# Input projection in two phases, squares taken from the transposed slabs, and fp32 gates for the recurrence

## The chip, the cores and the metric

One Trainium2 chip, all 8 cores. Each core computes 128 of the 1024 output tokens and everything of the past that these need; no core waits for another. The time is that of the slowest core in device microseconds (us), the median of several runs. Engines are called PE (TensorE), DVE (VectorE), ACT (ScalarE), POOL (GpSimd) and SP (SyncE, which here only issues transfers).

## What is computed

One pre-norm layer over x (1024 tokens x 1024 channels), cut to what matters here:

```
h = rmsnorm(x) ; z = h @ w_in                     # q_lat 256, kv_lat 128, k_rope 32, g_mla 512, x_rnn 512, g_rnn 512
q = rmsnorm(q_lat) @ w_q_b ; k, v from rmsnorm(kv_lat) @ w_kv_b ; rope on parts of q and k
y_mla = chunk-causal attention(q, k, v), 8 heads
xr = causal conv of width 4 over x_rnn, per channel
r, i = sigmoid(block-diagonal w_rg_a, w_rg_x @ xr + bias)
a = exp(-8 r softplus(-lru)) ; h_t = a_t h_(t-1) + sqrt(1 - a_t^2) (i_t xr_t)
y = [rmsnorm(y_mla) silu(g_mla), rmsnorm(h) silu(g_rnn)] ; out = rmsnorm(x + y @ w_out)
```

## The kernel before

**Layout.** Each core gets its own 128 tokens as the last of 1024 places, with their past in front of them. Channels are put on partitions: x arrives transposed as 8 slabs `x_raw[:, k, :]` of 128 channels x 1024 tokens, and the projection's weights for the recurrence as 8 pieces `wx_raw[:, k, :]` of 128 x 512. All of it is fp32. Most matmuls run on fp32r (the matmul's faster, less precise reading of four-byte numbers): an operand is split into a high part and the rest (`h_h`, `h_l`; `wx_h`, `wx_l`), and a product is made of three passes, high x high, high x low, low x high. Where both operands stay plain fp32 there is one matmul in the program, which the profile shows as two instructions.

**The order of work is written out by hand**, one list per engine; each engine goes through its list in order and waits on semaphores. The first half of the kernel is this:

- SP issues the loads: weights piece, slab, and from k = 2 on a row tile of x (`x_rows`, the same numbers with tokens on partitions) into a ring of 5 buffers `xst`; then `w_ql`, the gates' weights `gw_raw` (4 loads of 64-column blocks), the latents' weights `wl_raw`, and the 4 MB of `w_gate`.
- ACT makes `h_h` (`input_hi`) and squares each row tile with a sum per token (`square_rows`). DVE makes `h_l` (`input_lo`), POOL splits `wx_raw`.
- PE projects `x_rnn` as 4 channel tiles c of 128 channels x 1024 tokens (two PSUM banks each). `x_most` takes three and a half of them along with the slabs, that is 7 halves x 3 passes x 8 slabs; the last half needs bank 7, which first serves `spread_rstd`, and comes behind in `x_rest`. The norm's factor 1/rms per token is the same for all channels, and `spread_rstd` multiplies ones by diagonal matrices so that it stands in all 128 partitions (`rstd_bc`).
- The projection is then normalised into `xpad`: tiles 0 and 1 by DVE from PSUM, tiles 2 and 3 copied out by ACT (`copy_x`) and multiplied by POOL. The convolution is a first tap on ACT and three on DVE. The result is split for the gates' matmuls (`conv_hi` on ACT, `conv_lo` on POOL for tiles 0 and 1 and on DVE for 2 and 3) and goes through `rnn_gates(c)` on PE: 3 passes x 2 halves x 2 gates. ACT makes tanh and the two exponentials (`decays`), DVE `gate_input` and `reset`.
- Between the gates PE computes the latents of the 8 token tiles (`kv_latents(t)`, 16 matmuls each). DVE sums them (`sum_latents`), ACT squares them (`square_latents`), and when all 8 are squared POOL works through a list: the scale of the latents, rope of the keys, `kst`, rope of the queries, `qst`. PE transposes `qst` and can then begin `scores(0)`. In the meantime it has `own_gates` (fp32, 16 matmuls in pieces), the query projection and transposes.

The second half is the attention over 8 heads in an interleaved order, the output projection and the final norm; it hardly changes.

```
                load(x_raw[:, k, :], a["xT"][k], slab_in[k])
...
            if k >= 2:
                rows(k - 2)
...
        pool.wait_ge(xsq_done, NT)
        rstd(rstd_x[:, :], ssq_x[:, :], NT, D, rstdx_ready)
```

Of the kernel before, what the change touches and what calls it, by code (L numbers as in the profile page):

```python
# [20 lines left out]
P = 128  # L21
# [75 lines left out]
def build(nc, a, out):  # L97
# [39 lines left out]
    ssq_x, rstd_x, minus_half = new("ssq_x", [P, NT]), new("rstd_x", [P, NT]), new("minus_half", [P, NT])  # L137
    rstd_h, rstd_l = new("rstd_h", [P, NT], F32R), new("rstd_l", [P, NT])
# [15 lines left out]
    def column(name, i=0):  # L154
# [19 lines left out]
    ra, ig, wq, wkT, wv = packed(B, B + 32 * KB, ("ra", [P, NC, SEQ], F32), ("ig", [P, SEQ], F32),  # L174
                                 ("wq", [P, 2, H * QK], F32), ("wkT", [P, NC, KVR], F32), ("wv", [P, H * VD], F32))
    gT, yr, hsq = packed(B + 20 * KB, B + 26 * KB, ("gT", [P, NC, P], F32), ("yr", [P, NC, P], F32), ("hsq", [P, NC, P], F32))
    hsum, = packed(B + 30 * KB, B + 32 * KB, ("hsum", [P, P], F32))
    unused_o = ig

    C = region(8)  # L180
    xst = packed(C, C + 8 * KB, ("xst0", [P, D], F32), ("xst1", [P, D], F32))
    xr_h, xr_l = packed(C, C + 8 * KB, ("xr_h", [P, SEQ], F32R), ("xr_l", [P, SEQ], F32R))
    pth2, ptl2, o_sb, yn, ymn = packed(C, C + 8 * KB, ("pth2", [P, HALF], F32R), ("ptl2", [P, HALF], F32R),
                                        ("o_sb", [P, 2, P], F32), ("yn", [P, P], F32), ("ymn", [P, P], F32))
# [117 lines left out]
    def _(sync):  # L302
# [993 lines left out]
```

## Time and profile before

| | |
|---|---|
| median of 3 runs | 178.91 us (178.57 to 179.18) |
| the profiled execution | 178.16 us, its span 176.4 us on the slowest core (174.2 to 176.4 over the cores) |
| busy PE, PEld | 154.7 us (88%), 127.2 us (72%) |
| busy DVE, ACT, POOL | 115.4, 95.7, 106.6 us |
| read from HBM | 23.57 MB |

The span runs from a core's first instruction to its last; the 1.76 us between span and time lie outside of it. PE is the matmuls, PEld the loads of the stationary operand beside them. A busy PE isn't one at its peak: the clock that is granted to it varies, and the profile gives it as a share of 2.4 GHz.

### The profile page before, as it was taken

Reading aid. Unit: us, or ns where it says so; the run is one execution under the profiler, and the core shown is the slowest. Engines: PE = TensorE matmul, PEld = TensorE weight load, DVE = VectorE, ACT = ScalarE, POOL = GpSimd, SP = SyncE. Lnnn points to the kernel's source line nnn. Section 1 sums busy time; section 2 is a strip of 40 time slices with the busy share of each in tenths; the row PEclk is TensorE's granted clock in tenths of the full one; section 3 lists DMA queues with packets and bytes.
Section 4 is the critical chain, followed back from the end, with each engine's and each line's share of the span. In section 5 each row is a group of like instructions: output and inputs, shape, how many; then the busy total and the mean of one; then the engine's idle time right before and its main releaser. Section 6 shows DMA issues by size and latency. Waiting matters only on the chain.

```text
span 176.4 us, 2253 instructions; the slowest of 8 cores (174.2 to 176.4 us)
## 1 busy us (share of the span) xinstructions
PE 154.7 (88%) x802; PEld 127.2 (72%) x802; DVE 115.4 (65%) x163; ACT 95.7 (54%) x152; POOL 106.6 (60%) x106
## 2 busy tenths in 40 slices
PE   7499999998699499699999993399999999899950
PEld 6488888886588399598985470356799999798740
DVE  0342322284779999998636579567978686747761
ACT  3426625762180707649996694074776769652031
POOL 3396417505699299600036999981481999999620
PEclk9879999999999969999999999579999999999998
DMA  4799999999999920000000000000199870000002
GB/s 125 227 284 347 333 335 323 358 306 233 181 330 338 349 99 0 0 2 4 0 0 0 2 4 0 0 0 0 27 294 288 278 304 2 4 2 0 0 2 119
DMA packets 10315, 24.23 MB, mean 137 GB/s; under 512 B 1856, under 2 KB 4160, under 8 KB 10304
## 3 DMA queue, kind: packets, MB, share of 16 engines
q1 hardware_dynamic: 10160, 24.07, 43.5%
q8 instruction: 6, 0.10, 0.2%
q10 hardware_dynamic: 144, 0.03, 0.1%
q14 instruction: 5, 0.04, 0.1%
HBM read 23.57 MB, written 0.52 MB: 137 GB/s over the span
## 4 chain that ended last, share of the span: by engine, by line
PE 40%; POOL 23%; DMA 12%; SPq 12%; issue 6%; DVE 3%; ACT 2%; POOLq 0%; DVEq 0%; ACTq 0%
SPq L304 12%; PE ps L542 8%; DMA xst<-x_rows 8%; PE ps L569 6%; PE ps L455 6%; PE ps L619 5%; PE ps L428 5%; DMA gw_raw<-w_rg_x 4%; PE ps L554 4%; PE ps L490 3%; POOL xpad L1146 3%; POOL xr_l L1150 3%; POOL wl L1110 2%; POOL rstd L1121 2%; POOL rope_a L1130 2%
## 5 line engine op out<-in xcount | busy, mean ns | idle before, releaser
L905 DVE SCALAR_TENSOR_TENSOR h_l<-x_raw,par,h_h 128x1024 fp32r<-128x1024 f32 (+1 forms) x9 | 10.9, 1215 | 21.0 <-ACT h_h L672 21.0
L455 PE MATMUL ps<-wl,h_h 128*128 128x320 f32 x64 | 18.5, 362 | 2.3 <-ACT xpad L681 2.3
L354 PE MATMUL ps<-h_h,wx_l 128*128 128x512 f32 x64 | 18.6, 404 | 0.0
L919 DVE SCALAR_TENSOR_TENSOR xr<-xpad,par,xr 128x1024 f32<-128x1024 f32 x8 | 17.9, 2236 | 0.7 <-ACT xr L690 0.5
L672 ACT ACTIVATE h_h<-x_raw,par 128x1024 fp32r<-128x1024 f32 (+2 forms) x10 | 9.8, 981 | 15.6 <-DMA x_raw<-xT 15.6
L354 PE MATMUL ps<-h_l,wx_h 128*128 128x512 f32 x64 | 17.6, 390 | 0.0
L966 DVE TENSOR_TENSOR ptl<-ps,pth 128x256 fp32r<-128x256 f32 x32 | 11.9, 416 | 7.6 <-ACT pth L761 7.5
L354 PE MATMUL ps<-h_h,wx_h 128*128 128x512 f32 x57 | 15.9, 390 | 0.0
L490 PE MATMUL ps<-w_gate,h_own 128*128 128x512 f32 x32 | 15.8, 629 | 0.0
L1108 POOL TENSOR_SCALAR wx_h<-wx_raw 128x512 fp32r<-128x512 f32 x8 | 6.2, 781 | 15.5 <-DMA wx_raw<-w_x 15.4
L455 PE MATMUL ps<-wl,h_l 128*128 128x160 f32 x64 | 14.8, 252 | 0.0
L455 PEld LDWEIGHTS ps<-wl,h_h 128*128 128x128 f32 x64 | 12.6, 201 | 2.8 <-issue 2.7
L354 PEld LDWEIGHTS ps<-h_h,wx_l 128*128 128x128 f32 x64 | 12.5, 197 | 2.5
L354 PEld LDWEIGHTS ps<-h_l,wx_h 128*128 128x128 f32 x64 | 12.0, 188 | 2.5
L455 PEld LDWEIGHTS ps<-wl,h_l 128*128 128x128 f32 x64 | 12.7, 204 | 0.2
L761 ACT ACTIVATE pth<-ps 128x512 fp32r<-128x512 f32 x16 | 9.6, 600 | 5.0 <-PE ps L554 4.8
L354 PEld LDWEIGHTS ps<-h_h,wx_h 128*128 128x128 f32 x57 | 10.7, 188 | 2.2
L960 DVE TENSOR_REDUCE nmax<-ps 128x1 f32<-128x1024 f32 x8 | 9.8, 1224 | 3.7 <-PE ps L542 3.7
L1119 POOL TENSOR_TENSOR rstd<-rstd_x_sq,ssq_kv 128x4 f32<-128x4 f32 x2 | 0.9, 440 | 18.4 <-ACT unused_sq L719 18.4
L1110 POOL TENSOR_TENSOR wx_l<-wx_raw,wx_h 128x512 fp32r<-128x512 f32 x8 | 11.2, 1397 | 0.7
L754 ACT ACTIVATE probs<-ps,nmax 128x1024 f32<-128x1024 f32 x8 | 8.9, 1112 | 3.8 <-DVE nmax L960 3.8
L676 ACT ACTIVATE xst<-xst 128x1024 f32<-128x1024 f32 x8 | 8.5, 1063 | 4.2 <-DMA xst<-x_rows 4.1
(211 smaller groups left out, 429.9 us busy)
## 6 DMA issues: line engine op xcount, KB each, us to landing
xst<-x_rows SPq DMA_DIRECT2D x8, 512.0 KB, 16.2
w_gate<-w_gate SPq DMA_DIRECT2D x2, 2048.0 KB, 15.2
w_out<-w_out SPq DMA_DIRECT2D x2, 2048.0 KB, 14.9
x_raw<-xT SPq DMA_DIRECT2D x7, 512.0 KB, 12.5
wx_raw<-w_x SPq DMA_DIRECT2D x8, 256.0 KB, 11.0
w_ql<-w_ql SPq DMA_DIRECT2D x1, 1024.0 KB, 19.4
wq<-w_q SPq DMA_DIRECT2D x1, 768.0 KB, 6.3
wl_raw<-w_lat SPq DMA_DIRECT2D x1, 640.0 KB, 8.4
```

What stands on the lines that cost most here:

```text
L304: sync.dma_start(dst, src).then_inc(s, 16)
L354: mm = pe.matmul(ps[:, b + half, :], l[:, k, P * c:P * c + P], r[:, k, HALF * half:HALF * half + HALF], start=(first and n == 0), stop=last)
L455: mm = pe.matmul(ps[:, kv_bank(t), 0:n], l, r, start=(k == 0 and i == 0), stop=(k == KD - 1 and i == 1))
L490: mm = pe.matmul(ps[:, 4 + half, :], h_own[:, k, :], w_gate[:, k, HALF * half:HALF * half + HALF], start=(k == 0), stop=(k == KD - 1))
L542: mm = pe.matmul(ps[:, b + half, :], l, r[:, HALF * half:HALF * half + HALF], start=(i == 0), stop=(i == 3))
L569: mm = pe.matmul(ps[:, 4, 0:2 * P], l[:, j, :], r[:, c], start=(j == 0 and m == 0), stop=(j == NT - 1 and m == 2))
L672: act.activation(h_h[:, k, c], x_raw[:, k, c], ACT.Copy, scale=column("g_in", k)).then_inc(h_hi, 1)
L905: dve.scalar_tensor_tensor(h_l[:, k, c], x_raw[:, k, c], column("g_in", k), f32(h_h[:, k, c]), ALU.mult, ALU.subtract).then_inc(h_lo, 1)
L919: after(dve.scalar_tensor_tensor(y, xpad[c][:, k:k + SEQ], column("conv_w", k * NC + c), y, ALU.mult, ALU.add))
L960: dve.tensor_reduce(nmax[:, n:n + 1], pair(score_bank(n)), AX.X, ALU.max, negate=True).then_inc(max_ready, 1)
L966: dve.tensor_tensor(ptl[v % 3][:, c], ps[:, 2 + v % 2, c], f32(pth[v % 3][:, c]), ALU.subtract).then_inc(pt_lo, 1)
L1110: pool.tensor_tensor(lo, raw, f32(hi), ALU.subtract).then_inc(lo_sem, 1)
```

## The change

1. **No row tiles.** The 8 loads of `x_rows` (4 MB) and their ring go. ACT squares each slab (`square_slab`), slab 0 into SBUF and the others into PSUM pairs 4 and 6 in turn; DVE adds them up (`add_squares`), in front of the same slab's `input_lo`; PE sums over partitions (`sum_squares`, 8 matmuls with one column); DVE adds eps (`spread_diagonals`), POOL takes the power -1/2, DVE makes plain fp32 diagonals.
2. **Two phases of the projection.** Weight columns 0 to 255 (`EARLY`) come with the slabs, the others (`LATE`) in two loads behind them. `x_early` makes channel tiles 0 and 1, `x_late(2)` and `x_late(3)` one tile each. POOL splits the halves apart, and waits after late piece 3 for the sum of squares. `spread_rstd` is in `x_late(2)` behind slab 2.
3. **All four tiles are normalised by DVE from PSUM**; `copy_x` and POOL's `normalise_x` go.
4. **The gates read plain fp32** (`gw_raw`, `xr`); `conv_hi`, `conv_lo` and the split of `gw_raw` go.
5. **New orders** on PE, ACT and DVE, and other places in SBUF (`ra`, `ig`, `wo_h`) that leave what they are read by as it was.

```diff
         for k in range(KD):
-            load(wx_raw[:, k, :], a["w_x"][k], wx_in[k])
+            load(wx_raw[:, k, EARLY], a["w_x"][k][:, EARLY], wx_in[k])
...
-            if k >= 2:
-                rows(k - 2)
+        for i in range(2):
+            ks = slice(4 * i, 4 * i + 4)
+            load(wx_raw[:, ks, LATE], a["w_x"][ks, :, LATE].rearrange("k p n -> p k n"), wx_rest_in[i])
...
+        def x_late(c):
+            if c == NC - 1:
+                pe.wait_ge(bc_copied, 2)
+            for k in range(KD):
+                pe.wait_ge(wx_rest_lo, k + 1)
                 for n in (0, 2, 1):
+                    mm = x_pass(k, c, 2 * c, n, (0, 1), k == 0, k == KD - 1 and n == 1)
+                if c == 2 and k == 2:
+                    spread_rstd()
             mm.then_inc(x_ready, 1)
...
         def rnn_gates(c):
             if c == 0:
-                pe.wait_ge(gw_lo, 1)
-                pe.wait_ge(normed_dve, 2)
-            pe.wait_ge(xr_lo, c + 1)
+                pe.wait_ge(rg_in, 64)
+                pe.wait_ge(normed, 2)
+            pe.wait_ge(conv_done, c + 1)
...
-                for n, (l, r) in enumerate(passes(gw_h, gw_l, xr_h, xr_l)):
-                    for half in range(2):
+                for half in range(2):
+                    mm = pe.matmul(ps[:, 2 * g + half, :], gw_raw[:, g, c, :], xr[c][:, HALF * half:HALF * half + HALF],
+                                   start=True, stop=True)
...
         warm_up()
-        x_most()
-        x_rest()
+        x_early()
+        sum_squares()
+        x_late(2)
+        rnn_gates(0)
+        x_late(3)
         query_latents()
-        kv_latents(0)
-        for c in range(NC):
-            rnn_gates(c)
-            for t in range(2 * c + 1, min(2 * c + 3, NT)):
-                kv_latents(t)
-            if c == 1:
-                transpose_query_latents()
+        rnn_gates(1)
+        for t in range(0, 4):
+            kv_latents(t)
+        transpose_query_latents()
+        rnn_gates(2)
+        for t in range(4, NT):
+            kv_latents(t)
+        rnn_gates(3)
...
+        def square_slab(k):
+            if k >= 3:
+                act.wait_ge(xsq_added, k - 2)
+            act.activation(squares[:, :] if k == 0 else pair(4 + 2 * (k % 2)), x_raw[:, k, :], ACT.Square).then_inc(xsq_done, 1)
...
         first_tap(0)
         first_tap(1)
         first_tap(2)
-        conv_hi(0)
-        copy_x(3)
-        square_queries()
-        first_tap(3)
         for c in range(NC):
-            if c + 1 < NC:
-                conv_hi(c + 1)
             gate_tanhs(c)
...
+        def add_squares(k):
+
+            dve.wait_ge(xsq_done, k + 1)
+            if k >= 2:
+                dve.wait_ge(xsq_added, k - 1)
+            dve.tensor_tensor(squares[:, :], pair(4 + 2 * (k % 2)), squares[:, :], ALU.add).then_inc(xsq_added, 1)
...
         for k in range(KD):
+            if k >= 1:
+                add_squares(k)
+            else:
+                dve.wait_ge(xsq_done, 1)
             input_lo(k)
...
+        spread_diagonals()
+        normalise_x(0)
+        normalise_x(1)
         convolve(0)
         convolve(1)
+        normalise_x(2)
+        convolve(2)
+        gate_input(0)
+        reset(0)
+        normalise_x(3)
+        convolve(3)
+        gate_input(1)
         sum_latents(0)
...
+        for k in range(KD):
+            pool.wait_ge(wx_rest_in[k // 4], 16)
+            split(wx_h[:, k, LATE], wx_l[:, k, LATE], wx_raw[:, k, LATE], wx_rest_hi, k + 1, wx_rest_lo)
+            if k == 3:
+                pool.wait_ge(ssq_copied, 1)
+                pool.tensor_tensor(rstd_x[:, :], rstd_x[:, :], minus_half[:, :], ALU.pow).then_inc(rstdx_ready, 1)
         pool.wait_ge(lat_in, 16)
         split(wl[:, :, 0:LAT], wl[:, :, LAT:], wl_raw[:, :, LAT:], wl_hi, 1, wl_lo)
```

On DVE `reset(3)` now stands ahead of the scaling of the latents (`latf`), and on ACT `square_latents` of tiles 4 to 7 ahead of `gate_tanhs(3)`.

## Rows read from the trace of the kernel before

**Rows 1.** The page's slices, 40 of 4.41 us, tenths busy and GB/s.

```profile
PE   7499999998699499699999993399999999899950
GB/s 125 227 284 347 333 335 323 358 306 233 181 330 338 349 99 0 0 2 4 0 0 0 2 4 0 0 0 0 27 294 288 278 304 2 4 2 0 0 2 119
```

**Rows 2.** The chain that ended last: start us, us, what.

```profile
81.11 2.83 PE ps L428 x12
...
90.85 2.08 PE ps L455 x16
...
93.95 0.69 POOL rstd L1119
...
102.91 1.32 POOL rope_a L1129
```

**Rows 3.** PE in order of time: start us, us, instructions, idle before and releaser.

```profile
11.82 1.75 PE L354 MATMUL ps<-h_l,wx_h 128*128 128x512 f32 x7
13.41 1.75 PE L354 MATMUL ps<-h_h,wx_h 128*128 128x512 f32 x7
...
55.60 3.62 PE L437 MATMUL ps<-w_ql,h_own 128*128 128x256 f32 x16
61.51 0.39 PE L455 MATMUL ps<-wl,h_h 128*128 128x320 f32 x1 [2.28 <-ACT xpad L681]
...
73.69 0.73 PE L428 MATMUL ps<-xr_h,gw_h 128*128 128x512 f32 x2 [1.41 <-POOL xr_l L1150]
...
97.05 3.60 PE L490 MATMUL ps<-w_gate,h_own 128*128 128x512 f32 x8
...
112.92 1.94 PE L525 MATMUL ps<-const,qst 128*98 128x128 f32 x8 [5.37 <-POOL qst L1140]
...
116.96 1.03 PE L542 MATMUL ps<-latT_h,qabs_h 128*128 128x512 f32 x2
```

**Rows 4.** Three stretches: us, PE, PEld, DVE, ACT, POOL busy (instructions), PEclk, DMA, GB/s.

```profile
8.00:10.00 2.00, 2.00 (x7) 1.71 (x7) 0.88 (x2) 0.53 (x3) 1.14 (x2) 0.50 1.04 347
...
61.50:65.00 3.50, 3.49 (x16) 3.50 (x17) 3.46 (x2) 0.23 (x2) 3.50 (x2) 0.57 0.38 145
...
113.00:117.00 4.00, 4.00 (x13) 2.65 (x13) 3.09 (x1) 2.08 (x3) 3.25 (x3) 0.55 0.00 0
```

**Rows 5.** ACT, DVE and POOL in order of time, up to 44 us.

```profile
7.68 0.72 ACT L672 ACTIVATE h_h<-x_raw,par 128x512 fp32r<-128x512 f32 x1 [0.33 <-DMA x_raw<-xT]
...
13.47 1.15 ACT L672 ACTIVATE h_h<-x_raw,par 128x1024 fp32r<-128x1024 f32 x1 [2.35 <-DMA x_raw<-xT]
14.72 1.06 ACT L676 ACTIVATE xst<-xst 128x1024 f32<-128x1024 f32 x1
...
14.65 1.29 DVE L905 SCALAR_TENSOR_TENSOR h_l<-x_raw,par,h_h 128x1024 fp32r<-128x1024 f32 x1 [1.78 <-ACT h_h L672]
...
36.99 1.23 DVE L1006 TENSOR_TENSOR h_own<-h_h,h_l 128x1024 f32<-128x1024 f32 x1
...
41.27 0.16 DVE L899 TENSOR_SCALAR sp<-sp 128x4 f32<-128x4 f32 x1
...
41.94 1.66 POOL L1114 TENSOR_TENSOR rstd_x<-rstd_x,minus_half 128x8 f32<-128x8 f32 x1
```

**Rows 6.** POOL and DVE where they meet.

```profile
49.70 1.27 POOL L1108 TENSOR_SCALAR wl<-wl_raw 128x1280 fp32r<-128x1280 f32 x1
51.05 2.96 POOL L1110 TENSOR_TENSOR wl<-wl_raw,wl 128x1280 fp32r<-128x1280 f32 x1
...
60.53 2.36 POOL L1150 TENSOR_TENSOR xr_l<-xr,xr_h 128x1024 fp32r<-128x1024 f32 x1 [3.57 <-ACT xr_h L699]
...
109.95 2.27 POOL L1139 TENSOR_SCALAR qst<-qst 128x256 fp32r<-128x256 f32 x1
...
50.14 1.21 DVE L912 TENSOR_TENSOR xpad<-ps,rstd_bc 128x1024 f32<-128x1024 f32 x1
...
60.59 3.38 DVE L919 SCALAR_TENSOR_TENSOR xr<-xpad,par,xr 128x1024 f32<-128x1024 f32 x1
```

More of the change, by code:

```diff
@@ L361, in warm_up, with x_early @@
             for _ in range(7):
-                pe.matmul(ps[:, 7, 0:P], ones[:, :], ones[:, :], start=True, stop=True)
-        def x_most():
-            tiles = [(c, (0, 1)) for c in range(NC - 1)] + [(NC - 1, (0,))]
+                pe.matmul(ps[:, 3, 0:P], ones[:, :], ones[:, :], start=True, stop=True)
+        def x_early():
+            tiles = (0, 1)
             pe.wait_ge(wx_hi, 1)
@@ L402, in spread_rstd @@
-        def spread_rstd(half):
-            pe.wait_ge(diag_ready, 2 * half + 2)
-            if half == 1:
-                pe.wait_ge(bc_copied, 1)
-            for i, diag in enumerate((diag_h, diag_l)):
-                mm = pe.matmul(ps[:, 7, :], ones_r[:, :], diag[:, 4 * half:4 * half + 4, :], start=(i == 0), stop=(i == 1))
-            mm.then_inc(bc_ready, 1)
-        def x_rest():
-            pe.wait_ge(bc_copied, 2)
-            for k in range(KD):
-                for n in (0, 2, 1):
-                    mm = x_pass(k, NC - 1, 6, n, (1,), k == 0, k == KD - 1 and n == 1)
+                for c in tiles:
+                    mm = x_pass(k, c, 2 * c, 1, (0, 1), False, k == KD - 1)
+                    if k == KD - 1:
+                        mm.then_inc(x_ready, 1)
@@ new lines, in sum_squares, with spread_rstd @@
+        def sum_squares():
+            pe.wait_ge(xsq_added, KD - 1)
+            for t in range(NT):
+                mm = pe.matmul(ps[:, 6, t:t + 1], squares[:, P * t:P * t + P], ones[:, 0:1], start=True, stop=True)
+            mm.then_inc(ssq_ready, 1)
+        def spread_rstd():
+            for half in range(2):
+                pe.wait_ge(diag_ready, half + 1)
+                pe.matmul(ps[:, 6 + half, :], ones[:, :], diag[:, 4 * half:4 * half + 4, :], start=True, stop=True).then_inc(bc_ready, 1)
@@ L790, in _ @@
                 act.activation(sp[:, 2, :], sp[:, 1, :], ACT.Exp, scale=-1.0).then_inc(sp_exp, 1)
-            if k >= 2:
-                square_rows(k - 2)
-        for t in range(KD - 2, NT):
-            square_rows(t)
+            square_slab(k)
         for half in range(2):
             act.wait_ge(bc_ready, half + 1)
-            act.activation(rstd_bc[:, HALF * half:HALF * half + HALF], ps[:, 7, :], ACT.Copy).then_inc(bc_copied, 1)
-        copy_x(2)
+            act.activation(rstd_bc[:, HALF * half:HALF * half + HALF], ps[:, 6 + half, :], ACT.Copy, scale=float(D)).then_inc(bc_copied, 1)
         first_tap(0)
@@ L811, in _ @@
                 decays(c)
+            if c == 0:
+                first_tap(3)
+                square_queries()
             if c == 1:
+                for t in range(0, 4):
+                    square_latents(t)
                 copy_query_latents()
-            for t in ((), (0, 1), (2, 3), (4, 5, 6))[c]:
-                square_latents(t)
-        square_latents(NT - 1)
+            if c == 2:
+                for t in range(4, NT):
+                    square_latents(t)
         decays(NC - 1)
```

196 lines of the change are left out of this document (66 added, 130 removed).

## The prediction

> **What bounds the kernel now.** I read the page's slices first. PE is at nine tenths nearly everywhere and never idle for long, while the DMA engines move 280 to 360 GB/s for the first thirteen slices, about 57 us, and then nothing [rows 1]. So I ask of each stretch: is PE short of work, or is the work itself the time? The chain of waits answers for the middle: from 50 us to 113 us it runs through PE's latents and gates, enters POOL at 93.95 us, once the last latents are summed and squared, and stays there until `qst` is ready [rows 2]. In the order of time the reader sees PE's holes: 2.28 us ahead of the first latents, 1.41 us ahead of the second gates, 5.37 us ahead of the transposes of `qst` [rows 3]. The third view is the granted clock: 0.57 in the 3.5 us behind the first of these holes and 0.55 in the 4 us behind the last, where full speed is 1.0 (2.4 GHz) and 0.5 is 1.2 GHz [rows 4]. Behind `scores(0)` at 116.96 us [rows 3] the order is the same before and after, and its weights' load is issued by a semaphore of that part, so it all moves with `scores(0)`. The question is then when the 8 latents are ready (PE ends them at 90.85 + 2.08 = 92.93 us [rows 2]), how long POOL's list takes from there, and in what state PE's clock is at its end.
>
> **Prices.** A split matmul of 512 columns follows the one before it by (13.41 - 11.82) / 7 = 0.227 us [rows 3]. A token tile of latents (16 matmuls) costs 2.08 us, one `rnn_gates` 2.83 us for 12 [rows 2]. Plain fp32: 8 instructions of 512 columns took 3.60 us, ends included [rows 3], so about 0.43 us each; a new `rnn_gates` is 4 matmuls, 8 instructions, 3.5 us. Full-width ops (1024 columns): DVE about 1.2 us [rows 5, 6], ACT 1.15 and 1.06 us [rows 5], POOL with two operands 2.36 us [rows 6], so a piece of 256 columns about 0.6 us plus 0.4 us for its copy (not in the trace at this width; a quarter of the wider one and a small overhead).
>
> **POOL and DVE shut each other out.** In [rows 6] DVE's three-operand op began at 60.59 us, beside a POOL op from 60.53 to 62.89, and took 3.38 us: 2.30 us of waiting and 1.1 of its own. The DVE op at 50.14 us that reads PSUM and one SBUF operand took 1.21 us although POOL worked on `wl` all through it. So `input_lo` and the taps collide with POOL, and the new `normalise_x` does not. The Trainium skill (SBUF — State Buffer, "Who interferes with whom") words this as a lock: a DVE op with two SBUF inputs and a GpSimd op that reads SBUF exclude each other for a whole instruction, one with a single SBUF input goes free. The trace agrees in both rows; the rule speaks against the new place of the `wl` split, and for `add_squares`, which reads one operand from PSUM.
>
> **Step 1, the first phase.** The row tiles go (4 MB, 12 us of DMA at 340 GB/s). A slab with its early weights is 0.655 MB, 1.9 us. Nothing runs at that pace, since four rates meet: ACT 1.15 + 1.06 = 2.2 us per slab, DVE 1.2 + 1.2 = 2.4 us, plus up to 0.6 us behind a POOL op, say 2.6; PE 12 x 0.227 = 2.72 us. PE is the slowest, barely. It starts late, though: DVE now waits for the square of slab 0 ahead of `input_lo(0)`, and behind that wait stand all the low parts that PE needs. The third piece of slab 0 came at 7.68 us [rows 5]; with 128 KB less ahead of it about 7.5, square done 9.1, `h_l` 10.6. From there PE needs 0.9 + 7 x 2.72 = 20.0 us: 30.6. The clock was 0.50 at 8 to 10 us [rows 4] after similar gaps; I add 1.1 us (0 to 2): `x_early` ends at 31.7. `sum_squares`: 16 instructions bound by their weight loads, between 0.1 and 0.2 us each; 1.6, as most small matmuls here follow at 0.1: 33.3.
>
> **Step 2, the factor and the second phase.** `x_late(2)` is 48 x 0.227 = 10.9 us and the spreading 4 x 0.43 = 1.7 us in it: 45.9. The spreading is due after 3 slabs, at 37.4. DVE: low part 7 at 14.0 + 6 x 2.6 = 29.6, `h_own` and the softplus as before (36.99 to 41.43, 4.4 us [rows 5]) 34.0, copy 0.2, POOL's power 1.7 [rows 5], two diagonals of 0.7 each (half of a full-width op) 37.4. On time, with nothing to spare. POOL holds late pieces 4 to 7 behind its wait for the sum: 36.0 to 40.5, PE needs the fifth at 40.5, the others later: covered. Then `wl`, 1.3 + 3.0 us [rows 6], 40.5 to 44.8. DVE: factor spread 39.1, ACT's copy 39.7, two normalisations 42.1, and the first taps meet POOL's 3 us on `wl`: I let them wait until 44.8, then 3 x 1.2, `conv_done(0)` at 48.5. PE stands from 45.9 to 48.5: **2.6 us of a new stall** (0 if the two don't meet, 4 if they alternate), and as behind the hole of 2.28 us the clock falls: at 0.57 for 3.5 us it costs 3.5 x 0.43 = 1.5 us (0 if it doesn't fall). Gates(0) 3.5, `x_late(3)` 10.9: 48.5 + 3.5 + 10.9 + 1.5 = 64.4, against 55.60 before [rows 3] with no gates done.
>
> **Step 3, the latents.** Queries 3.5, gates(1) 3.5, four tiles 8.3, transposes 0.2, gates(2) 3.5, four tiles 8.3: 64.4 + 27.3 = 91.7 us against 92.93. The rest waits for nothing by this count: DVE's taps for tile 3 end about 70.5 and gates(3) stands last; `first_tap(2)` on ACT, which holds up the tanhs of gates(0), is covered by `x_late(3)`. The old holes of 2.28 and 1.41 us with the low clock (5.2 us), and one of four gates that moves behind the latents (2.8), pay for a projection that ends 5.3 us later apart from its gates, and 3 x 0.7 us of dearer gates, up to half a microsecond of rounding. **Front moved: -1.2 us.**
>
> **Step 4, POOL's list.** It starts 1.2 us earlier and is the same instructions. At 109.95 us one of them took 2.27 us, where the copy of a quarter's width has about 0.4 [rows 6], as DVE's scan stood in its way. ACT and with it DVE's scans come about 2 us later than before (gates(3) and its tanhs now lie behind the latents), so POOL's last ops run ahead of that scan: between 0 and -1.9 us; I take half, **-0.9 us**. `qst` at about 110.8 us, and the queries' rope, at 102.91 before [rows 2], isn't held up: its input is there at about 100.3.
>
> **Step 5, PE at the end of the list.** PE has gates(3), 3.5 us, in what was its hole of 5.37 us. So the hole shrinks to 5.37 - 3.5 - 0.9 = 1.0 us, and I take it that the clock stays up: at 0.55 the 4.0 us from 112.92 to 116.96 had 2.7 us of work at full speed. **-1.3 us.** If it falls, 0.
>
> **Sum.** -1.2 - 0.9 - 1.3 = -3.4 us, against the profile's own 178.16: 174.8. The median lies 0.75 us above that execution: **175.5 us**.
>
> **Rivals.**
> A, the forecast (0.45): 175.5, its own range 174 to 177.3.
> B, no new stall (0.25): POOL is done with `wl` before the taps want it, or the clock stays up. For it: everything that POOL has to do there is short and the loads come 12 us earlier. Against: late pieces 4 to 7 are kept back until the sum is there. It gives back 1.5 to 4.1 us: 171.4 to 174, middle 172.8. PE's hole at the end then stays covered, as both fronts move together.
> C, DVE is the late one at the hand-over (0.12): `scan(1)` and `latn_l`, 2 us later, push the first row maximum, and a fallen clock takes the 1.3 us back: 175.5 + 1.9 + 1.3 = 178.7, no change. Against: neither op is needed for `scores(0)`, and a little delay of the maximum is covered by the matmuls behind it.
> D, slower (0.18): the feeding of the first phase. Low parts now stand behind the sums of squares on one engine and on ACT's second op. If both DVE ops meet POOL ops each time, a slab costs 2.4 + 2 x 0.6 = 3.6 us, not 2.72, `input_lo(7)` ends at 14.0 + 6 x 3.6 = 35.6, 6 us late, and the factor, the spreading and the gates all 6 us behind: 181.5. It decides from 3.15 us per slab (3.4 / 6 = 0.57 above my 2.6). For it: the rates lie within 12% of each other. Against: the op that reads PSUM went free.
>
> **How the numbers follow.** Less than 0.3% can't be told from no change here. Range: B's 171.4 at the low end; at the high end up to 179.3, which takes C in and leaves out D. 171.4 to 179.3 leaves out about 2 in 10. Faster by over 0.3% (below 178.4): A, B and a little of C, 0.73. Same: C's rest, 0.09. Slower: D, 0.18.
>
> **What would show it.** The last slab's matmuls end at 31 to 32 us; PE waits 2 to 3 us for DVE's taps at about 46 and runs on a clock near 0.57 after it; the last latents end at 91 to 92; a hole of about 1 us ahead of `qst`; `scores(0)` at 113.5. DVE above 3 us per slab up to 30 us would show D; no wait at 46 us would show B. The number is wrong above all if one of the two clock terms goes the other way.

## The result: slower, 181.14 us against 179.05 us

Median of four executions each, on one chip: before 179.05 us (178.57 to 179.18), after **181.14 us** (180.93 to 182.16), ratio 1.0133, 95% interval 1.009 to 1.0177. The change made the kernel slower. The forecast was 175.5 us, and the time lies outside the predicted range of 171.4 to 179.3. Executions in which one die ran at a lower clock, or which took over 1.5% longer than the fastest of the same kernel, are left out of the figures below; that leaves two of b1 and e1, three of b2, d1 and e3, and five of a1 and a3, and the profiles of a1 and d1 are of such an execution.

The page of the kernel after, its slices (40 of 4.48 us) and its chain, core 1, against [rows 1, 2] (the last line is each engine's share of the chain of waits; q is an engine's sequencer):

```profile
PE   7597999999769999999999999993999989799960
...
PEclk9999999999978999999999999999699999999998
...
GB/s 92 217 323 308 318 344 226 286 293 321 139 0 4 0 0 129 164 0 7 0 0 0 0 0 4 0 0 32 332 298 336 176 0 0 0 4 0 4 0 117
...
PE 66%; DVE 17%; DMA 5%; ACT 5%; issue 2%; SPq 2%; POOL 0%; POOLq 0%; DVEq 0%; ACTq 0%
```

The first run of loads now ends some 49 us into the span. PE has two new weak places, at the slices of 45 to 54 us and of 121 to 125 us, each with a lower clock in it or behind it. And POOL, 23% of the chain before, is gone from it; DVE has 17%. In the order of time on PE of the same core, against [rows 3]:

```profile
32.91 1.84 PE L388 MATMUL ps<-ones,squares 128*128 128x1 f32 x16
...
38.85 2.26 PE L394 MATMUL ps<-diag,ones 128*128 128x512 f32 x4
...
51.05 5.37 PE L416 MATMUL ps<-xr,gw_raw 128*128 128x512 f32 x8 [3.10 <-DVE xr L911]
...
94.18 3.60 PE L416 MATMUL ps<-xr,gw_raw 128*128 128x512 f32 x8
...
112.25 1.04 PE L513 MATMUL ps<-const,qst 128*98 128x128 f32 x8
113.13 1.88 PE L478 MATMUL ps<-w_gate,h_own 128*128 128x512 f32 x4
114.49 0.97 PE L530 MATMUL ps<-latT_h,qabs_h 128*128 128x512 f32 x2
...
125.16 0.66 PE L542 MATMUL ps<-const,probs 128*128 128x128 f32 x4 [3.02 <-ACT probs L732]
```

The hole of 5.37 us ahead of `qst` [rows 3] is gone: PE comes to those transposes without a wait. In its place stand 3.10 us ahead of `rnn_gates(0)` and 3.02 us ahead of the first transposes of `probs`. The clock falls behind both:

```profile
51.00:56.40 5.40, 5.35 (x9) 2.36 (x10) 4.80 (x4) 0.49 (x1) 0.00 (x0) 0.68 0.00 0
...
125.00:130.00 5.00, 4.84 (x18) 3.98 (x19) 5.00 (x5) 3.17 (x6) 3.71 (x2) 0.66 1.00 318
```

(Each line has the window's length, the busy time of PE, PEld, DVE, ACT and POOL, and third from the end the granted clock: 0.68 and 0.66.) On core 4 the same hole of 3.02 us stands ahead of `probs`, and no fall follows it:

```profile
125.00:130.00 5.00, 5.00 (x29) 4.25 (x29) 5.00 (x7) 3.15 (x5) 4.04 (x2) 1.00 1.00 345
```

Core 1 is the slowest of eight. Behind the first hole the eight instructions of `rnn_gates(0)` took 5.37 us on two cores and 3.67 us on the other six, so that one fall costs 1.7 us and only where it happens. The fall behind the second hole came on six cores: these took 47.9 us from the first transposes of `probs` to PE's last instruction, and cores 4 and 7, where the clock stayed at 1.00, took 44.6. For comparisons between kernels I therefore take the **median over the eight cores** of when PE (or DVE) reaches a mark, from the profiled execution:

```
start of, us             before   after   b1     e3     e2     c1     e1     e4
rnn_gates(0)              63.7    50.6   59.8   57.6   58.4   47.5   60.0   57.9
end of last latents       92.1    92.3   88.3   87.4   89.0   89.1   88.5   88.5
PE transposes qn          99.6   103.3   95.8   98.4  100.0  100.1   96.0   99.5
DVE scale_input(0)       101.8   105.5   98.0  100.6  102.2  100.3   96.2   99.7
PE transposes qst        112.1   110.2  108.3  105.3  106.9  107.6  106.6  107.0
scores(0)                116.1   112.4  112.5  107.6  109.1  109.9  108.8  109.3
first row maximum (DVE)  118.8   119.4  115.1  114.6  116.1  112.3  111.2  111.7
first probs transposes   123.9   123.1  120.2  118.2  119.8  117.4  116.3  116.8
end of last PE instr.    168.9   170.6  164.8  165.9  167.3  162.8  160.5  162.2
```

(The columns b1 to e4 are experiments below; rows that begin with "end" give an end, all others a start.) `scores(0)` begins 3.7 us earlier than before. The first row maximum, which needs only `scores(0)` and DVE, is 0.65 us later: between the two lay 2.7 us, now 7.0. DVE's and ACT's order of time there, core 1:

```profile
104.30 0.20 ACT L793 ACTIVATE sp<-ones 128x1 f32<-128x1 f32 x1
105.98 0.60 ACT L713 ACTIVATE qnT<-ps 128x512 f32<-128x512 f32 x1 [1.48 <-PE ps L466]
106.47 2.00 ACT L726 ACTIVATE mh<-mh 128x1024 f32<-128x1024 f32 x2
...
107.56 1.44 DVE L937 TENSOR_TENSOR xr<-mh,xr 128x1024 f32<-128x1024 f32 x1 [3.78 <-ACT mh L726]
109.03 2.37 DVE L942 TENSOR_TENSOR_SCAN mh<-ra,xr 128x1024 f32<-128x1024 f32 x1
...
115.08 3.28 DVE L942 TENSOR_TENSOR_SCAN mh<-ra,xr 128x1024 f32<-128x1024 f32 x1
118.29 3.31 DVE L1038 TENSOR_TENSOR latn_l<-latf,latn_h 128x1024 fp32r<-128x1024 f32 x1
121.53 2.34 DVE L946 TENSOR_REDUCE nmax<-ps 128x1 f32<-128x1024 f32 x2
...
112.87 7.66 POOL L1128 TENSOR_TENSOR xr<-mh,xr 128x1024 f32<-128x1024 f32 x2
```

ACT's roots (L726) stand in its order behind the copy of the transposed queries, and that waits for PE's transposes of `qn`. These stand behind all gates and all latents in both kernels, and PE comes to them 3.7 us later (99.6 to 103.3): `rnn_gates(3)` moved behind the latents, so the latents are in time and what stands behind both is not. Everything from the roots on is 3.6 us later (`scale_input(0)` 101.8 to 105.5). From there to the row maximum DVE has a list without a gap, 14.0 us long on every core, and its second scan and `latn_l` meet POOL's two `scale_input`: 3.28 and 3.31 us, where the same instructions take 2.28 and 1.22 us in c1 below.

### The profile page after: what moved, and what is told of

Its sections match the earlier page's. It is cut to its first block, busy times and chain, and to the rows that moved or that the text cites. A ratio compares the mean times of both kernels' runs of the same rounds, so it can differ in the third digit from the quotient of the medians.

```text
span 179.2 us, 2240 instructions; the slowest of 8 cores (174.1 to 179.2 us)
## 1 busy us (share of the span) xinstructions
PE 160.4 (89%) x800; PEld 124.1 (69%) x800; DVE 117.1 (65%) x167; ACT 88.5 (49%) x138; POOL 98.6 (55%) x115
## 4 chain that ended last, share of the span: by engine, by line
PE 66%; DVE 17%; DMA 5%; ACT 5%; issue 2%; SPq 2%; POOL 0%; POOLq 0%; DVEq 0%; ACTq 0%
PE ps L345 17%; PE ps L443 9%; PE ps L416 9%; PE ps L530 7%; PE ps L607 6%; DMA x_raw<-xT 5%; PE ps L557 5%; PE ps L542 3%; DVE mh L942 3%; DVE xr L910 3%; PE ps L478 3%; DVE ymn L967 2%; PE ps L425 2%; DVE latn_l L1038 2%; SPq L301 2%
## 5 line engine op out<-in xcount | busy, mean ns | idle before, releaser
L345 PE MATMUL ps<-h_l,wx_h 128*128 128x512 f32 x64 | 18.9, 397 | 1.5 <-DVE h_l L878 1.5
L416 PE MATMUL ps<-xr,gw_raw 128*128 128x512 f32 x32 | 16.2, 653 | 3.1 <-DVE xr L911 3.1
L345 PE MATMUL ps<-h_h,wx_h 128*128 128x512 f32 x60 | 18.3, 405 | 0.0
L443 PE MATMUL ps<-wl,h_h 128*128 128x320 f32 x64 | 17.4, 354 | 0.0
L1090 POOL TENSOR_SCALAR wx_h<-wx_raw 128x256 fp32r<-128x256 f32 x16 | 10.1, 632 | 13.0 <-DMA wx_raw<-w_x 13.0
L910 DVE SCALAR_TENSOR_TENSOR xr<-xpad,par,xr 128x1024 f32<-128x1024 f32 x8 | 12.9, 1608 | 2.9 <-ACT xr L676 2.8
L676 ACT ACTIVATE xr<-xpad,par 128x1024 f32<-128x1024 f32 x4 | 4.9, 1240 | 19.0 <-DVE xpad L903 19.0
L1092 POOL TENSOR_TENSOR wx_l<-wx_raw,wx_h 128x256 fp32r<-128x256 f32 x16 | 13.0, 810 | 1.3
L416 PEld LDWEIGHTS ps<-xr,gw_raw 128*128 128x128 f32 x32 | 6.5, 208 | 10.4 <-issue 10.3
L542 PE MATMUL ps<-const,probs 128*128 128x128 f32 x64 | 10.1, 283 | 3.0 <-ACT probs L732 3.0
```

What stands on the lines that cost most here:

```text
L345: mm = pe.matmul(ps[:, b + half, :], l[:, k, P * c:P * c + P], r[:, k, HALF * half:HALF * half + HALF], start=(first and n == 0), stop=last)
L416: mm = pe.matmul(ps[:, 2 * g + half, :], gw_raw[:, g, c, :], xr[c][:, HALF * half:HALF * half + HALF], start=True, stop=True)
L443: mm = pe.matmul(ps[:, kv_bank(t), 0:n], l, r, start=(k == 0 and i == 0), stop=(k == KD - 1 and i == 1))
L542: mm = pe.transpose(ps[:, 2 + v % 2, P * (2 * i + hh):P * (2 * i + hh) + P], probs[:, (2 * g + hh) % 4, P * j:P * j + P], ident)
L910: after(dve.scalar_tensor_tensor(y, xpad[c][:, k:k + SEQ], column("conv_w", k * NC + c), y, ALU.mult, ALU.add))
L1090: pool.tensor_scalar(hi, raw, 1.0, 0.0, ALU.mult, ALU.add).then_inc(hi_sem, 1)
```

## Experiments

Twelve kernels ran, on three chips. The time given is a median, the ratio is to the kernel before on the same chip. "Under the kernel after" is given by the medians and by the ratios where the two differ. First four edits to the kernel after, one each.

**a1: `latn_l` behind the first two row maxima.**

```diff
-        dve.wait_ge(latn_hi, 1)
-        dve.tensor_tensor(latn_l[:, :, :], latf[:, :, :], f32(latn_h[:, :, :]), ALU.subtract).then_inc(latn_lo, 1)
         for step in steps:
             kind = step[0]
             if kind == "O":
+                dve.wait_ge(latn_hi, 1)
+                dve.tensor_tensor(latn_l[:, :, :], latf[:, :, :], f32(latn_h[:, :, :]), ALU.subtract).then_inc(latn_lo, 1)
                 for c in POOL_SCALED:
                     scan(c)
```

> The changed kernel with one DVE op moved: latn_l (3.3 us, needed only by the first probs_latents) stands behind the first two row maxima, no longer ahead of them. Theory H (hand-over): the changed kernel loses at DVE's queue ahead of the first row maximum (121.53 us, with scores(0) begun at 114.49). Then the first maximum starts at about 118.4, right behind scan(1); PE's hole of 3.02 us ahead of the first transposed probabilities and the low clock behind it mostly go; 3 to 4.5 us faster than the changed kernel, 176.7 to 178. Rival F (front): the time is lost up to 94 us (a start held back, 3.1 us of wait for the taps with a low clock behind it) and what comes later only passes it on; then latn_l is merely late elsewhere, under 0.5 us, 181. Rival W: the collisions of POOL's split of w_out with ymn (1.7 and 2.0 us) set the end; then at most 1 us.

Measured: 178.52 us, ratio to before 1.0005 (0.9953 to 1.0058), 1.3 to 1.4% under the kernel after. That is the direction of theory H and less than its 3 to 4.5 us. The first row maximum starts at 117.6 us, and the hole of 3.02 us ahead of `probs` is gone on seven cores of eight (0.8 us on the other).

**a2: ACT's roots ahead of its copy of the transposed queries.**

```diff
-        copy_transposed_queries()
         roots((0, 1))
+        copy_transposed_queries()
```

> The changed kernel with ACT's first two square roots ahead of its copy of the transposed queries, so that they needn't wait for PE to come to that transpose. Theory H: DVE's list from scale_input(0) to the first maximum starts about 2 us earlier (105.5, not 107.56) and with it the maximum; 1.5 to 3 us faster than the changed kernel, 178 to 179.5. Rival F: PE's position sets it, nothing is gained, 181. Rival W: under 0.5 us.

Measured: 177.92 us, 0.9893 (0.9818 to 0.9968), 1.8% (by ratios 2.4%) under the kernel after. DVE's list starts 1.9 us earlier (`scale_input(0)` 103.6), the first row maximum only 0.4 us (119.0), as `latn_l` still meets POOL. PE's order of time, DVE's and POOL's, core 6:

```profile
114.01 1.08 PE L513 MATMUL ps<-const,qst 128*98 128x128 f32 x8 [0.40 <-POOL qst L1122]
...
124.00 0.66 PE L542 MATMUL ps<-const,probs 128*128 128x128 f32 x4
...
114.89 2.28 DVE L942 TENSOR_TENSOR_SCAN mh<-ra,xr 128x1024 f32<-128x1024 f32 x1
117.09 3.36 DVE L1038 TENSOR_TENSOR latn_l<-latf,latn_h 128x1024 fp32r<-128x1024 f32 x1
120.37 2.34 DVE L946 TENSOR_REDUCE nmax<-ps 128x1 f32<-128x1024 f32 x2
...
106.93 1.60 POOL L1113 TENSOR_TENSOR rope_b<-qpe,const 128x256 f32<-128x256 f32 x1
108.60 2.60 POOL L1114 TENSOR_TENSOR rope_b<-rope_b,rope_a 128x256 f32<-128x256 f32 x1
```

PE starts `scores(0)` 2.1 us later (114.55 at the median core), because POOL's rope of the queries now meets DVE's `scale_input(0)` and first scan (1.60 and 2.60 us, where the same two took 0.73 and 0.74 in the kernel after). On this core PE reaches the transposes of `probs` with nothing to wait for, on the others with at most 0.5 us, and in the 5 us behind them the clock stays at 1.00 on all eight. It gained by letting PE come later into a shorter hole.

**a3: POOL's split of `wl` behind the taps of tiles 0 and 1.**

```diff
-        pool.wait_ge(lat_in, 16)
-        split(wl[:, :, 0:LAT], wl[:, :, LAT:], wl_raw[:, :, LAT:], wl_hi, 1, wl_lo)
...
+        pool.wait_ge(conv_done, 2)
+        pool.wait_ge(lat_in, 16)
+        split(wl[:, :, 0:LAT], wl[:, :, LAT:], wl_raw[:, :, LAT:], wl_hi, 1, wl_lo)
```

> The changed kernel with POOL's split of the latents' weights (1.3 + 3.8 us, from 43.4 us) put behind the second convolution, so that it doesn't meet the taps of tile 0. The recorded explanation of the 3.1 us wait ahead of the first gates is POOL's lock: conv_done(0) then comes at about 48.3, the wait shrinks to 0.5 us, and the low clock behind it (8 fp32 instructions in 5.37 us, not 3.43) goes as well: front 4.5 us earlier, 4 to 5 us faster than the changed kernel, 176 to 177. If the taps are slow for another reason: no change, 181. All theories of the later part say that this gain is passed on whole.

Measured: 178.98 us, 0.9958 (0.9903 to 1.0014), 1.2% (by ratios 1.7%) under the kernel after: 2.2 us, half of what was expected. DVE's first two taps and POOL, kernel after (core 1), then a3 (core 7):

```profile
44.38 5.20 DVE L910 SCALAR_TENSOR_TENSOR xr<-xpad,par,xr 128x1024 f32<-128x1024 f32 x2 [0.18 <-ACT xr L676]
...
43.37 1.26 POOL L1090 TENSOR_SCALAR wl<-wl_raw 128x1280 fp32r<-128x1280 f32 x1
44.72 3.77 POOL L1092 TENSOR_TENSOR wl<-wl_raw,wl 128x1280 fp32r<-128x1280 f32 x1
```

```profile
46.05 2.61 DVE L910 SCALAR_TENSOR_TENSOR xr<-xpad,par,xr 128x1024 f32<-128x1024 f32 x2 [0.18 <-ACT xr L676]
...
53.97 1.27 POOL L1090 TENSOR_SCALAR wl<-wl_raw 128x1280 fp32r<-128x1280 f32 x1 [9.37 <-issue]
...
50.12 3.24 PE L416 MATMUL ps<-xr,gw_raw 128*128 128x512 f32 x7 [0.51 <-DVE xr L911]
```

The taps take 2.61 us instead of 5.20, the hole shrinks from 3.10 to 0.51, `rnn_gates(0)` starts 2.2 us earlier (48.4), and behind it the clock stays up on all eight cores (3.67 us for the eight instructions). The hole is 2.4 us shorter at the median core, and the last latents, the first row maximum and PE's last instruction are all 2.3 us earlier. The hole of 3.02 us ahead of `probs` stays on six cores.

**a4: the end of the softplus behind `normalise_x(2)`**, off DVE's way to the factor.

```diff
-        softplus_end()
         spread_diagonals()
...
         normalise_x(2)
+        softplus_end()
```

> The changed kernel with DVE's 4.1 us of small softplus ops moved from ahead of the norm's factor to behind the third normalisation. The factor's way (sum, power, diagonals) starts when PE has the sum, about 1.3 us earlier; so do the taps of tile 0 and POOL's late pieces. Expected under every theory: first gates 1.3 us earlier, 1 to 1.5 us faster than the changed kernel, 179.7 to 180.2. If PE's wait ahead of the gates is set by POOL's split of the latents' weights alone, which starts when the late pieces are done, the same 1.3 us; if that split starts by its load's landing, 0.

Measured: 181.33 us, 1.0139 (1.0096 to 1.0181): nothing. The softplus was not in the way: at the median core it ended at 34.78 us and PE's sum at 34.75, and DVE's next step for the factor starts at 34.97 in a4 and at 35.06 in the kernel after.

**c1: a1, a2 and a3 together.**

> The changed kernel with the three edits that each touch one meeting point: latn_l behind the first two maxima, the two roots ahead of the transposed queries' copy, the latents' weights split behind the second convolution. Theory H (DVE's list at the hand-over, set by the roots and by collisions with POOL, is what made the change slower, on top of a front that gained nothing because of one collision): the gains add in part; scores(0) begins at 110.5 to 111, the first maximum at 113 to 114.5 right behind it, no hole ahead of the transposed probabilities; 174 to 176, faster than the kernel before by 1.5 to 3%. Rival F (only the front counts, the hand-over edits moved a hole by luck): not below the best of the single edits, 177.5 to 178.5.

Measured: **172.15 us**, 0.961 (0.9555 to 0.9666), 5.0% under the kernel after and more than the 174 to 176 expected. Core 6, DVE and PE:

```profile
109.67 2.28 DVE L942 TENSOR_TENSOR_SCAN mh<-ra,xr 128x1024 f32<-128x1024 f32 x1
113.49 1.23 DVE L946 TENSOR_REDUCE nmax<-ps 128x1 f32<-128x1024 f32 x1 [1.54 <-PE ps L530]
115.34 1.22 DVE L946 TENSOR_REDUCE nmax<-ps 128x1 f32<-128x1024 f32 x1 [0.62 <-PE ps L530]
116.48 1.22 DVE L1041 TENSOR_TENSOR latn_l<-latf,latn_h 128x1024 fp32r<-128x1024 f32 x1
...
111.09 0.97 PE L530 MATMUL ps<-latT_h,qabs_h 128*128 128x512 f32 x2
```

Now DVE waits for PE, not PE for DVE, and `latn_l` takes 1.22 us instead of 3.31. The first row maximum comes 7.1 us earlier than in the kernel after.

**d1: `rnn_gates(3)` ahead of the last two latent tiles**, with ACT's squares and DVE's sums moved alike.

```diff
-        for t in range(4, NT):
+        for t in range(4, 6):
             kv_latents(t)
         rnn_gates(3)
+        for t in range(6, NT):
+            kv_latents(t)
```

> The changed kernel with rnn_gates(3) put back between the latents of tiles 5 and 6, its tanhs and DVE's part with it, as the order before had it. Theory H: the roots wait for PE's transpose of the queries, whose place in PE's sum of work is the same, so DVE's list starts as late (105.5 in the middle core); the latents end 3.4 us later (95.7), POOL's list and scores(0) with them (115 to 116), and the hole moves ahead of qst. Not faster than the changed kernel: between -0.5 and +2 us. Rival O (the new order of the gates, with gates(3) behind the latents, is what holds the roots back): DVE's list starts 3 us earlier and the kernel is 2 to 3 us faster, 178 to 179.

Measured: 179.12 us, 0.9979 (0.9901 to 1.0058), 1.1% (by ratios 1.5%) under the kernel after, which I had not expected. In its profile PE's transposes of `qn` stay at 103.7 and `scale_input(0)` at 105.9 us: it is the sum of PE's work ahead of `qn` that times the roots, and not the place of `rnn_gates(3)` in it. The gain looks like that of a2: `scores(0)` comes 3.8 us later (116.2), PE then waits for nothing at the transposes of `probs` on any core, and from there to its last instruction it takes 45.1 us, not 47.9.

**b1: the kernel before with the fp32 gates alone**, no splits of `gw` and `xr`.

```diff
-            pe.wait_ge(xr_lo, c + 1)
+            pe.wait_ge(conv_done, c + 1)
...
-                for n, (l, r) in enumerate(passes(gw_h, gw_l, xr_h, xr_l)):
...
+                    mm = pe.matmul(ps[:, 2 * g + half, :], gw_raw[:, g, c, :], xr[c][:, HALF * half:HALF * half + HALF],
+                                   start=True, stop=True)
```

> The kernel before with only the gates changed: plain fp32 matmuls, without the splits of the gates' weights and of the convolution's result. From the rows of before: PE pays 4 x 0.6 us, 2.4; the holes of 2.28 and 1.41 us and the low clock behind the first (1.5) go, as the 4 us split of the gates' weights and the split of xr no longer stand ahead of POOL's normalisation. Expected: 1.5 to 3 us faster than the kernel before, 176 to 177.5. Rival: fp32 gates themselves cost more than they free, 1 to 2.5 us slower than before, 180 to 181.5; then they would be the cause of the change's loss.

Measured: 175.0 and 175.1 us (two executions), 0.9766 (0.9683 to 0.9849). One part of the change is a clear gain of 4 us, more than expected; what is left of the change therefore costs 6 us. Between the end of the projection and the transposes of `qn`, PE stood for 2.7 us in the kernel before (median core) and stands for none here.

**b2: the kernel before with a1 and a2.**

> The control: the kernel before with the two edits at the hand-over (latn_l behind two maxima, roots ahead of the transposed queries' copy). In the kernel before, DVE had 2.1 us in hand ahead of its first maximum and POOL's list of ropes set the time. Theory H says that the edits repair something that the change broke, so here they give nothing: within 0.5% of the kernel before, 178 to 180. Rival (these are improvements of any version and say nothing of the change): 1.3 to 2.4% faster, as in the changed kernel, 175 to 176.7.

Measured: 174.88 us, 0.975 (0.9688 to 0.9813). This control failed: I had held that these edits repair what the change broke, and they gain as much where nothing was broken, there in part by moving the scans and the queries' rope apart. PE on core 7 of b2:

```profile
105.19 1.08 PE L518 MATMUL ps<-const,kst 128*98 128x128 f32 x8 [1.92 <-POOL kst L1140]
...
110.74 1.04 PE L525 MATMUL ps<-const,qst 128*98 128x128 f32 x8
```

The hole of 5.37 us ahead of `qst` [rows 3] has become one of 1.92 us ahead of `kst`, and `scores(0)` begins at 113.0 instead of 116.1 us. That a1 and a2 help says nothing on its own of where the change lost its time. Three more kernels were made to ask it from the other side.

**e1: the kernel before with fp32 gates, a1 and a2**, and **e2: the kernel after with one swap**:

```diff
         x_late(2)
-        rnn_gates(0)
         x_late(3)
+        rnn_gates(0)
         query_latents()
```

> The kernel before with three edits alone: the fp32 recurrence gates (2.3% faster by themselves), ScalarE's roots ahead of its copy of the transposed queries, and latn_l behind the first two row maxima (2.5% together in the kernel before). It still has the row tiles and the projection in one phase. It stands against the changed kernel with the same hand-over edits and the later wl split, 172.15 us (ratio 0.961 to before). Theory P (the two-phase projection, with all normalisations on DVE and the new PE order, costs time of its own, whatever the hand-over is): the two gains add up, 0.977 x 0.975 = 0.952, 170.5 us, at or below the changed kernel with its edits. Theory Q (the two gains are the same microseconds, as both shorten what stands ahead of scores(0), and the two-phase projection is then worth its place): 0.965 to 0.977, 173 to 175 us, slower than the edited changed kernel by 0.5% or more. Last latents at about 88.3 us either way.

> The changed kernel with one swap in PE's order: rnn_gates(0) behind x_late(3), not ahead of it. PE then has 10.9 us of projection in the place where it stands 3.1 us for DVE's taps. Theory S (the stall at 48 us, with the low clock behind it on some cores, is what the front lost): x_late(3) ends at about 59, gates(0) at 62.5, the last latents at 89 instead of 92.3 (median core), the time 1.5 to 2.5% below the changed kernel, 177 to 178.5 us. Rival L (the stall only moves: gates(0)'s tanhs, decays and DVE's op on the gate input now come 11 us later, and what stood between them, first_tap(3) and the taps of tile 3, holds the latents up; or the later end is set by DVE's list at the hand-over): last latents within 1 us of 92.3, time within 0.5% of 181.

Measured: e1 170.5 and 171.5 us (two executions; before had one on that chip, 180.95, so no interval), and e2 **175.95 us** (175.81 to 176.18). Theory P held for e1, the gains add. Theory S held for e2, at more than its price: every mark from the last latents to the last PE instruction is 3.3 us earlier than in the kernel after, and the time 5.2 us. The 3.3 us are the stall, 2.9 us at the median core, and little else. The other 1.9 us are the slowest core's: by spans, core 1 of the kernel after (179.2) was the only one with both falls of the clock; those with the second alone took 176.9 to 177.4, core 4 with the first alone 175.7, core 7 with neither 174.1. In e2 nothing is left of the first, and the slowest core took 174.0. This split rests on one profiled execution of each.

**e3: the kernel before with fp32 gates and the new order behind the projection** (queries, gates 0 and 1, four latent tiles, gates 2, four tiles, gates 3).

> The kernel before with fp32 gates (175.0 us, 0.977 by themselves) and then the changed kernel's order on PE behind the projection: queries, gates(0), gates(1), four latent tiles, transposes, gates(2), four tiles, gates(3) last; ACT's squares and DVE's list follow it. The projection is as before. Theory O (moving the last gates behind the latents costs time: ACT's last tanhs, decays and roots come later than POOL's list, so scale_input(0) moves from 98 to about 102 us, and DVE's scan(1) and latn_l meet POOL's list and the first row maximum): latents end earlier than 88.3 by 2 to 3 us, yet the time is 1% or more above that of the fp32 gates alone, 177 to 179 us. Rival F (the order is harmless and the front's lateness alone is the loss): the earlier latents carry over, 173 to 175.5 us.

Measured: 175.24 us (174.67 to 175.82, three executions), the same as b1. The number is rival F's; what is seen is one half of theory O. `qst` and `scores(0)` come 3.0 and 5.0 us earlier than in b1, `scale_input(0)` comes 2.6 us later, and the first row maximum gains 0.5 us. DVE, b1 (core 5) and e3 (core 2):

```profile
110.09 3.37 DVE L1049 TENSOR_TENSOR latn_l<-latf,latn_h 128x1024 fp32r<-128x1024 f32 x1 [1.90 <-POOL latn_h L1190]
116.75 1.23 DVE L955 TENSOR_REDUCE nmax<-ps 128x1 f32<-128x1024 f32 x1 [3.28 <-PE ps L541]
```

```profile
112.28 3.31 DVE L1053 TENSOR_TENSOR latn_l<-latf,latn_h 128x1024 fp32r<-128x1024 f32 x1
115.52 2.34 DVE L959 TENSOR_REDUCE nmax<-ps 128x1 f32<-128x1024 f32 x2
```

In b1 DVE waits 3.28 us for PE at the row maximum; in e3 it waits for nobody, and PE's gain ends there. That the move of the last gates makes DVE late is not shown. The same work stands ahead of `qn` in b1 and e3, and PE comes to it 2.6 us later in e3 because it stands for 2.0 us on the way, where b1 stands for none. Core 0 of e3:

```profile
62.03 3.70 PE L427 MATMUL ps<-xr,gw_raw 128*128 128x512 f32 x8 [0.94 <-DVE xr L920]
...
73.27 0.41 PE L454 MATMUL ps<-wl,h_h 128*128 128x320 f32 x1 [1.36 <-DVE zkv L927]
```

With the first two gates side by side, the second waits for its taps and a later latent tile for DVE's sum.

**e4: e2 with a1 and a2**, the change cleared of both troubles.

> The changed kernel with the swap of rnn_gates(0) and x_late(3) (175.95 us by itself) and the two hand-over edits, ScalarE's roots ahead of the copy of the transposed queries and latn_l behind the first two row maxima. It stands against the kernel before with fp32 gates and the same hand-over edits, whose two undisturbed executions took 170.5 and 171.5 us with the last latents at 88.4 and scores(0) at 108.8 us. Theory W (the two-phase projection replaces work that PE did not wait for and adds 16 small matmuls of 1.8 us and a dearer spreading to PE): even cleared of its stall it is no faster than one phase, last latents at 89.0, scores(0) at about 109.5, 171 to 172.5 us. Rival G (the saved 4 MB of loads and the shorter work on ScalarE do pay once both the stall and the hand-over are clear): 168.5 to 170.5 us, below the one-phase kernel.

Measured: 171.56 us (171.34 to 172.09), 0.9542 (0.9455 to 0.9629). Theory W held: no faster than e1. Windows of 8 to 12, 12 to 20 and 44 to 54 us, core 0, e1 and then e4 (the window's length, then PE's busy time and instructions; the clock, DMA share and GB/s last):

```profile
8.00:12.00 4.00, 4.00 (x12) 3.32 (x13) 2.41 (x3) 1.97 (x3) 2.93 (x4) 1.00 0.96 303
12.00:20.00 8.00, 8.00 (x35) 6.51 (x34) 3.42 (x3) 4.60 (x6) 4.39 (x4) 1.00 1.00 337
...
44.00:54.00 10.00, 10.00 (x45) 8.26 (x44) 6.29 (x6) 4.49 (x5) 6.99 (x3) 1.00 1.00 310
```

```profile
8.00:12.00 4.00, 3.15 (x7) 2.05 (x8) 1.49 (x3) 3.34 (x5) 2.00 (x4) 0.56 0.84 285
12.00:20.00 8.00, 8.00 (x30) 6.45 (x29) 7.95 (x7) 7.23 (x8) 5.50 (x9) 0.79 1.00 304
...
44.00:54.00 10.00, 10.00 (x45) 8.28 (x45) 9.81 (x6) 1.15 (x2) 3.85 (x3) 1.00 0.24 95
```

On this core PE is busy all through the projection in both, from 12 us on. The 4 MB that are no longer loaded did not feed anything faster (45 matmuls in the same 10 us at 310 and at 95 GB/s), while the two-phase projection adds 1.84 us of `sum_squares` and a dearer spreading (2.26 us of PE, where the kernel before had 1.46), and its first stretch has 10 instructions fewer by 20 us, with the clock at 0.56 and 0.79. At PE's transposes of `qn` e4 is 3.5 us behind e1 (99.5 and 96.0).

## Why the prediction was wrong

**Where the time went, in one chain of kernels:**

```
before                                                   179.05
+ fp32 gates                                   (b1)      175.0     -4.0
+ new PE order behind the projection           (e3)      175.2     +0.2
+ two phases, slab squares, DVE normalises     (e2)      175.95    +0.7
+ rnn_gates(0) between the two phases          (after)   181.14    +5.2
```

The step from e3 to e2 also moves the queries between the first two gates. These are medians from three chips, on which the kernel before took 179.05, 179.2 and 180.95 us, so a term of 0.2 or 0.7 is no more than "about nothing". The two large ones stand, the 5.2 us with what was said of the slowest core above: 3.3 at the median core.

**Step 1 (31.7 us)**: `sum_squares` begins at 32.9, 1.2 us later than forecast. From the second sum on the slabs keep PE's pace as predicted: DVE began its sums 2.3 to 2.9 us apart. Rival D didn't happen.

**Step 2 (stall 2.6 us, clock 1.5 us)**: the mechanism was right, taps against POOL on `wl`, and a3 shows it. The hole was 3.10 us on core 1 and 2.9 at the median core, and `rnn_gates(0)` began at 50.6, 2.1 us later than forecast. The clock fell on two cores of eight. For the median core the two errors cancel, and its first latents began at 71.6 us, as 64.4 and the queries and one gate (7.1 us) give. For the slowest core they add, and the time is the slowest core's. The stall and its clock were put at 4.1 us. Without them the kernel is 2.2 us faster by a3, which leaves 0.5 us of the hole, and 5.2 us by e2, which leaves none; at the marks of the median core it is 2.3 and 3.3 us. So about 3 us of price are shown, and how much comes on top depends on what else the slowest core meets.

**Steps 3 and 4**: last latents 91.7 forecast, 92.3 measured at the median core, but 94.3 on core 1; transposes of `qst` forecast at 110.8, median 110.2. "Front moved -1.2 us" was +0.2 by medians.

**Step 5 and the sum, where it failed.** `scores(0)` was forecast at 113.5 and came at 112.4 (by medians 3.7 us earlier than before, where 3.4 were forecast), and the hole ahead of it closed altogether. The failing step is the one ahead of all terms: "Behind `scores(0)` at 116.96 us [rows 3] the order is the same before and after", "so it all moves with `scores(0)`". It doesn't; the next instruction behind it is DVE's row maximum, and DVE's list ahead of that hangs on ACT's roots, these on `qnT` in ACT's order, and that on all of PE's work ahead of the transposes of `qn`. I had the 3.5 us of `rnn_gates(3)` in PE's hole as free and wrote that ACT and the scans come "about 2 us later"; they came 3.6 us later, and the 3.7 us gained at `scores(0)` were 0.65 us lost at the maximum. DVE's list from `scale_input(0)` to the maximum takes 14.0 us when it waits for nothing, in the kernel after as in e2 and e3, so even my 2 us would have put the maximum at 117.8 at the median core, 2.4 us behind the 115.4 that the old 118.8 less the forecast 3.4 us gives. At the median core the account against before is: -3.7 us up to `scores(0)`, +4.3 from there to the maximum, +1.0 from the maximum to PE's last instruction, together +1.7 (rounded). That a gain at `scores(0)` ends at DVE's list is seen in e3 too, without the new projection.

**Rival C** was this mechanism, at a chance of 0.12 and 178.7 us. Its second term, a fallen clock ahead of `scores(0)`, did not come: from the transposes of `qst` to `scores(0)` it was 2.2 us, 4.0 before. Its argument against (a delayed maximum is covered by the matmuls behind it) held in part: the first `probs` transposes came 0.8 us earlier than before. But they came behind a hole of 3.02 us with the clock at 0.66 after it on six cores. From them to PE's last instruction these take 47.9 us, where the median before was 45.2, and the two cores without the fall take 44.6. So the fall and what follows from it cost 3.3 us: 1.7 in the 5 us at 0.66, and the rest mostly in two later waits for DVE's `ymn`, 0.87 and 1.19 us, where the two cores have one of 0.4. The hole by itself cost nothing behind it. The forecast had no term for either. The result lies 2.4 us above even C's 178.7; on the core that sets it, the latents alone are 2.6 us later than forecast, with the late start of `rnn_gates(0)` and the fall behind the stall.

**On locks.** The Trainium skill (SBUF — State Buffer, "Who interferes with whom") has DVE's second port shared with GpSimd as an exclusive lock. The trace agrees: taps 5.20 against 2.61 us, `latn_l` 3.31 against 1.22, a scan 3.28 against 2.28, each beside a POOL instruction and away from it, while `add_squares`, with one operand in PSUM, took 1.21 us with POOL at work.

**A reading.** The prediction has the DMA engines at 280 to 360 GB/s for the first thirteen slices. The row has fourteen busy ones, and four of the first thirteen lie below that (125, 227, 233 and 181). No term of the sum rests on it.

That low part 0 could go ahead of the square of slab 0 was not tried: `h_l` lies in the place of `x_raw`, so the slab must be squared before its low part is written.

## To carry to other kernels

An instruction moved from ahead of a mark into the hole behind it brings the mark forward, and nothing that stands behind both: follow the next step behind the mark you forecast (here the row maximum) back on every engine, not only on the one that waited before. A gate placed between two long phases needs its input chain timed to its start; placed behind them the same work waited for nothing, and that one line was worth 3.3 us at the median core and 5.2 us in the time. Removed traffic pays where the trace shows an engine short of data; here PE did the same 45 matmuls in 10 us at 310 and at 95 GB/s.

## What the hardware showed that was not expected

The fall of the clock behind a hole is not the same on all cores: behind the same stall of 2.8 to 3.1 us two of eight cores ran `rnn_gates(0)` at 5.37 us and six at 3.67. In a1, a2, a4 and d1, with the same stall, four, three, seven and four cores took over 5 us; with the stall near 0.5 us (a3) none did. And a kernel can gain from PE arriving later: a2 starts `scores(0)` 2.1 us later than the kernel after and ends 3.2 us earlier.
